# Expert slots of three sizes laid end to end, and the modulation's bias as one row

## The diff under test

The slots come in lanes of 32. Ranks 2 to 5 get 192 slots (six lanes), ranks 0, 1 and 6 to 31 get 128, ranks 32 to 63 get 64. They are laid end to end over 50 passes in an order that keeps the experts for a pass near their mean, so an expert may begin in the middle of a pass and end in the next. The overflow loop of each engine is entered only if there are overflow blocks. The bias of layer 0's modulation is loaded as one row ahead of the weights and added by a small matmul in the accumulation of each chunk; the two loads that spread it over 128 partitions are gone, and the addition of VectorE becomes a copy.

```diff
--- before.py
+++ after.py
@@ -44,11 +44,9 @@
 ROUTED_SCALE = 2.5
 
 RING = 4
-CYCLES = E // RING
-NP = 3 * CYCLES
-NS = 2 * CYCLES
+LANE = 32
+LANES = P // LANE
 OVER = 34
-NBLK = NP + OVER
 FEW = 8
 PK = 4
 CG = 6
@@ -59,23 +57,37 @@
 R_MASK, R_COS, R_SIN, R_END = 0, 384, 640, 896
 
 
-def rank_of(q):
-
-    cycle, part = divmod(q, RING)
-    return 2 * cycle + part if part < 2 else NS + 2 * cycle + part - 2
-
-
-def lane_of(q):
-
-    cycle, part = divmod(q, RING)
-    if part < 2:
-        return 3 * cycle + part, 0, P
-    return 3 * cycle + 2, 64 * (part - 2), 64 * (part - 1)
+def load_order():
+
+    sizes = [4] * 2 + [6] * 4 + [4] * 26 + [2] * 32
+    free = {s: [r for r in range(2, E) if sizes[r] == s] for s in (6, 4, 2)}
+    left = [[6, 2]] * 4 + [[4]] * 26 + [[2, 2]] * 14
+    order, lanes = [(0, 4), (1, 4)], 8
+    while left:
+        even = E / sum(sizes)
+        group = min(left, key=lambda g: (abs(len(order) + len(g) - (lanes + sum(g)) * even), len(g)))
+        left.remove(group)
+        order += [(free[s].pop(0), s) for s in group]
+        lanes += sum(group)
+    return order
+
+
+ORDER = load_order()
+FIRST = [sum(s for _, s in ORDER[:q]) for q in range(E + 1)]
+NP = FIRST[E] // LANES
+NBLK = NP + OVER
 
 
 def lanes_of(n):
 
-    return [(q, *lane_of(q)[1:]) for q in range(E) if lane_of(q)[0] == n]
+    owner = [next(q for q in range(E) if FIRST[q] <= n * LANES + a < FIRST[q + 1]) for a in range(LANES)]
+    size = next(s for s in (4, 2, 1) if all(len({*owner[a:a + s]}) == 1 for a in range(0, LANES, s)))
+    return [(owner[a], a * LANE, (a + size) * LANE) for a in range(0, LANES, size)]
+
+
+def last_pass(q):
+
+    return (FIRST[q + 1] - 1) // LANES
 
 
 def constants():
@@ -88,10 +100,9 @@
     g = np.arange(GROUPS)
     small[:, C_LT:C_LT + 64] = (g[None, :] < g[:, None]).reshape(1, 64)
     for q in range(E):
-        n, lo, hi = lane_of(q)
-        small[:, C_RANK + q] = rank_of(q)
-        small[:, C_BASE + q] = n * P + lo
-        small[:, C_CAP + q] = hi - lo
+        small[:, C_RANK + q] = ORDER[q][0]
+        small[:, C_BASE + q] = FIRST[q] * LANE
+        small[:, C_CAP + q] = ORDER[q][1] * LANE
     e = np.arange(E)
     key = np.where(e < 2, 4096.0 * (2 - e), 0.0) - e / 128.0
     small[:, C_KEY:C_KEY + E] = key[None, :]
...
+        BMOD = [HT[0:1, :, :].rearrange("p k t -> p (k t)"), A(80, 2 * D, 1)]
         MODC = A(112, 2 * D)
         CX = A3(64, NC, D)
         HC = A3(72, NC, D)
@@ -327,14 +339,14 @@
 
 
         def sp_setup(sp):
+            sp.dma_start(BMOD[0], b_mod[0:1, 0:4 * D]).then_inc(sem("bmod_in"), 16)
+            sp.dma_start(BMOD[1], b_mod[0:1, 4 * D:6 * D]).then_inc(sem("bmod_in"), 16)
             sp_dense(sp, 0)
             sp.dma_start(ccol[:, 0:8], c.rearrange("a (p k) -> p (a k)", k=KD)).then_inc(sem("consts_in"), 16)
             sp.dma_start(ccol[:, 8:16], c_ctx.rearrange("(p k) -> p k", k=KD)).then_inc(sem("consts_in"), 16)
             sp.dma_start(K[:, :], c_small).then_inc(sem("consts_in"), 16)
             for n in range(1, SLOTS):
                 sp_dense(sp, n)
-            sp.dma_start(MODR[:, :], b_mod[0:1, :].to_broadcast([P, 6 * D])).then_inc(sem("bmod_in"), 16)
-            sp.dma_start(MODC, b_mod[0:1, 0:2 * D].to_broadcast([P, 2 * D])).then_inc(sem("bmod_in"), 16)
 
         def sp_layer0(sp):
             sp.dma_start(X[:, :, :], x[0].rearrange("(m p) d -> p m d", p=P)).then_inc(sem("x_in"), 16)
@@ -385,11 +397,13 @@
 
             return 2 * n if n < 4 else n + 4
 
-        def pe_lanes(pe, bank, w, done):
+        def pe_lanes(pe, bank, w, done, bias=None):
 
             for step in range(2):
                 for lane in range(4):
                     k = 2 * lane + step
+                    if bias is not None and (step, lane) == (1, 0):
+                        pe.matmul(ps[0:32, bank, :], ones[0:1, 0:32], bias, start=False, stop=False)
                     mm = pe.matmul(ps[32 * lane:32 * lane + 32, bank, :], cpad[:, k, :], w[:, k, :],
                                    start=step == 0, stop=step == 1)
             mm.then_inc(sem(done), 1)
@@ -398,11 +412,13 @@
 
 
             pe.wait_ge(sem("consts_made"), 6)
+            pe.wait_ge(sem("bmod_in"), 32)
 
             def rows(n):
                 w_wait(pe, W_MOD[0][n])
                 wait(pe, "mod_rows_out", n if n >= 2 else 0)
-                pe_lanes(pe, 6 + n % 2, W(W_MOD[0][n], KD, 512), "mod_rows_mm")
+                row = BMOD[n // 8][:, n % 8 * 512:n % 8 * 512 + 512]
+                pe_lanes(pe, 6 + n % 2, W(W_MOD[0][n], KD, 512), "mod_rows_mm", row)
                 used(pe, "mod_rows_mm", n + 1)
 
             def spread(n):
@@ -464,12 +480,11 @@
         MOD_0 = [(n, dst) for n in range(12) for dst in ([MODR, MODC] if n < 4 else [MODR])]
 
         def dve_mod(dve, steps):
-            dve.wait_ge(sem("bmod_in"), 32)
             for t in steps:
                 n, dst = MOD_0[t]
                 dve.wait_ge(sem("mod_mm"), t + 1)
                 d = dst[:, n * 512:(n + 1) * 512]
-                dve.tensor_tensor(d, ps[:, mod_bank(t), :], d, ALU.add).then_inc(sem("mod_add"), 1)
+                dve.tensor_copy(d, ps[:, mod_bank(t), :]).then_inc(sem("mod_add"), 1)
             dve.wait_ge(sem("mod_add"), t + 1)
 
 
@@ -1001,14 +1016,14 @@
                 if q == 3:
                     sp.wait_ge(sem("dense_used"), W_SH[l] + 1)
                 if q >= RING:
-                    sp.wait_ge(sem(f"gu_m_{l}"), lane_of(q - RING)[0] + 1)
+                    sp.wait_ge(sem(f"gu_m_{l}"), last_pass(q - RING) + 1)
                 if q not in ids:
                     ids[q] = sp_expert_id(sp, l, q)
                 sp_gate_up(sp, l, ids[q], q % RING)
 
             def down(q):
                 if q >= RING:
-                    sp.wait_ge(sem(f"y_mm_{l}"), 2 * lane_of(q - RING)[0] + 2)
+                    sp.wait_ge(sem(f"y_mm_{l}"), 2 * last_pass(q - RING) + 2)
                 sp_down(sp, l, ids[q], q % RING)
 
             sp.wait_ge(sem("dense_used"), W_OUT[l][1] + 1)
@@ -1032,7 +1047,7 @@
                 down(q - 1)
             down(E - 1)
             sp.wait_ge(sem("tables"), 3 * l + 3)
-            sp.wait_ge(sem(f"y_mm_{l}"), 2 * lane_of(E - 2)[0] + 2)
+            sp.wait_ge(sem(f"y_mm_{l}"), 2 * last_pass(E - 2) + 2)
             sp.dma_start(WSD, ws_down[l].rearrange("(p k) n -> p k n", k=2)).then_inc(sem("ws_in"), 16)
             nov = sp_nov(sp, l)
 
@@ -1050,8 +1065,9 @@
 
         def over_loop(eng, nov, pair):
 
-            with eng.Fori(0, FEW // 2) as i:
-                pair(i)
+            with eng.If(nov > 0):
+                with eng.Fori(0, FEW // 2) as i:
+                    pair(i)
             with eng.If(nov > FEW):
                 with eng.Fori(FEW // 2, OVER // 2) as i:
                     pair(i)
@@ -1286,7 +1302,7 @@
 
         def pe_gate_up(pe, l, n, p, lanes):
             pe.wait_ge(sem(f"xt_out_{l}"), n * 2 + 2)
-            for s, turn, lo, hi in lanes:
+            for s, turn in {s: turn for s, turn, lo, hi in lanes}.items():
                 pe.wait_ge(sem(f"wgu{s}_{l}"), turn * 32)
             for k in range(KD):
                 for s, turn, lo, hi in lanes:
@@ -1341,7 +1357,7 @@
             def over(i):
                 for p in range(2):
                     n, q = i * 2 + p + NP, 1 - p
-                    block = [(OVER_SLOT[p], i + CYCLES + 1, 0, P)]
+                    block = [(OVER_SLOT[p], i + E // RING + 1, 0, P)]
                     with pe.If(nov > i * 2 + p):
                         pe_gate_up(pe, l, n, p, block)
                         with pe.If(nov > i * 2 + p + 1):
```

## The computation

```python
N_EXPERTS, TOP_K, D_EXPERT, MOE_BLOCK = 64, 8, 256, 128

# every layer
m = jax.nn.silu(c) @ w_mod[i] + b_mod[i]
sh1, sc1, g1, sh2, sc2, g2 = jnp.split(m, 6)     # layer 0 also for c_ctx
h = rmsnorm(x, norm_g[i, 0]) * (1.0 + sc1) + sh1
x = x + g1 * mixer(h)
h2 = rmsnorm(x, norm_g[i, 1]) * (1.0 + sc2) + sh2
x = x + g2 * moe(h2)

def moe(h, ...):                                  # h: 512 x 1024, float32
    scores = jax.nn.sigmoid(h @ w_router)
    # best 8 of 64 experts for each token, out of the best 4 groups of 8
    # weights: scores of the eight, normalised, x 2.5
    # each expert, on its own tokens:
    a = jax.nn.silu(xb @ w_gate[e]) * (xb @ w_up[e])   # 1024 -> 256
    y = (a @ w_down[e]) * wt[:, None]                  # 256 -> 1024
    # routed = sum over the 8; plus one shared expert
```

## Baseline

| what | value |
|---|---|
| median of three runs | 2525.41 us |
| the profiled execution, its own time / its span | 2511.41 / 2509.6 us |
| granted TensorE clock, mean | 0.941 |
| 0 to 100 us: TensorE busy / DMA | 49.57 us / 380 GB/s |
| 380 to 1150 us: TensorE busy / DMA | 715.09 us / 321 GB/s |
| 1700 to 2400 us: TensorE busy / DMA | 650.91 us / 345 GB/s |
| DMA in the middle of the expert stages (62.7 us slices) | 377 to 421 GB/s |
| gate-up activations (L1362) | 101, two layers |

### Its profile

One profiled execution on the slowest core, in us unless ns is written; L12 is line 12 of the kernel. 1 busy time (PEld: TensorE's weight loads), 2 busy tenths in 40 slices (PEclk: granted clock), 3 DMA queues, 4 the chain that ended last, 5 costly groups with the idle time before them and its releaser, 6 DMA issues.

```text
span 2509.6 us, 21984 instructions
## 1 busy us (share of the span) xinstructions
PE 2239.7 (89%) x7676; PEld 1077.5 (43%) x7676; DVE 857.8 (34%) x1446; ACT 442.3 (18%) x880; POOL 236.5 (9%) x220
## 2 busy tenths in 40 slices
PE   3798889989999999986779999999799999999956
PEld 1444445544444444433335445445444444444422
DVE  1524443553111111110468668664431111111105
ACT  1103332111111111111122212111011111111111
POOL 0000000011111111110001000000021111111100
PEclk8899888989999999997889999999899999999978
DMA  9623441349999999965731111033499999999747
GB/s 378 247 97 114 142 146 62 134 192 399 421 414 414 394 392 383 382 269 211 265 126 46 47 34 46 0 113 134 158 391 421 410 402 405 386 377 400 286 187 254
DMA packets 156872, 632.19 MB, mean 252 GB/s; under 512 B 22985, under 2 KB 44609, under 8 KB 105058
## 3 DMA queue, kind: packets, MB, share of 16 engines
q1 hardware_dynamic: 127684, 563.72, 57.5%
q0 software_dynamic: 29088, 67.16, 6.8%
HBM read 610.32 MB, written 59.27 MB: 267 GB/s over the span
## 4 chain that ended last, share of the span: by engine, by line
PE 58%; DMA 27%; DVE 8%; issue 3%; SPq 2%; ACT 1%; POOLq 0%; POOL 0%; DVEq 0%; ACTq 0%; PEldq 0%
DMA arena<-in_w_up 21%; PE ps L1293 16%; PE ps L1312 8%; PE ps L1751 5%; PE ps L854 4%; PE ps L551 3%; PE ps L1803 3%; PE ps L1824 2%; PE ps L1284 2%; PE ps L744 2%; PE ps L1560 2%; DMA arena<-h_rows,arena 1%; PE ps L393 1%; PE ps L1245 1%; DMA features_major<-expert_rows 1%
## 5 line engine op out<-in xcount | busy, mean ns | idle before, releaser
L1293 PE MATMUL ps<-arena 128*64 128x512 f32 (+1 forms) x1616 | 504.5, 611 | 46.9 <-DMA arena<-in_w_up 43.1
L1312 PE MATMUL ps<-arena 128*128 128x512 f32 (+1 forms) x1064 | 369.0, 599 | 4.8 <-ACT arena L1366 3.3
L1293 PEld LDWEIGHTS ps<-arena 128*64 128x64 f32 (+1 forms) x1616 | 196.8, 161 | 309.6 <-issue 307.0
L1416 DVE TENSOR_TENSOR arena<-arena,ps 128x256 f32<-128x256 f32 x101 | 61.8, 612 | 723.9 <-ACT arena L1362 723.9
L1460 POOL DMA_INDIRECT arena<-h_rows,arena x101 | 102.9, 1018 | 1324.9 <-DVEq L1185 677.9
L1293 PE MATMUL ps<-modulation_rows,arena 128*128 128x512 f32 x512 | 225.1, 592 | 0.1
L1312 PEld LDWEIGHTS ps<-arena 128*128 128x128 f32 (+1 forms) x1064 | 135.0, 165 | 168.5 <-issue 166.6
L1422 DVE COPY arena<-ps 128x512 f32<-128x512 f32 x101 | 69.9, 692 | 302.0 <-PE ps L1312 302.0
L1751 PE MATMUL ps<-features_major,arena 128*128 128x512 f32 x384 | 167.8, 593 | 0.0
L1362 ACT ACTIVATE arena<-ps 128x256 f32<-128x256 f32 x101 | 38.9, 385 | 728.0 <-PE ps L1293 728.0
L1284 PE MATMUL ps<-constants,arena 128*128 128x128 f32 x808 | 111.0, 282 | 42.2 <-DMA arena<-h_rows,arena 42.2
(11 more groups left out here) (304 smaller groups left out, 2148.5 us busy)
## 6 DMA issues: line engine op xcount, KB each, us to landing
arena<-in_w_down SPq DMA_DIRECT2D x133, 1024.0 KB, 19.0
arena<-in_w_gate SPq DMA_DIRECT2D x101, 1024.0 KB, 10.4
arena<-in_w_up SPq DMA_DIRECT2D x101, 1024.0 KB, 20.1
arena<-in_w_mod SPq DMA_DIRECT2D x24, 2048.0 KB, 9.9
modulation_rows<-in_w_gate SPq DMA_DIRECT2D x32, 1024.0 KB, 12.2
modulation_rows<-in_w_up SPq DMA_DIRECT2D x32, 1024.0 KB, 23.1
features_major<-expert_rows SPq DMA_DIRECT2D x44, 512.0 KB, 5.1
arena<-in_w_in_c SPq DMA_DIRECT2D x12, 1024.0 KB, 5.3
```

Of the source, the lines that this page charges most:

```text
L1293: mm = pe.matmul(ps[lo:hi, 2 + p, :].rearrange("p (h f) -> p h f", h=2), EXT[p][:, k, lo:hi], WGU[s][:, :, k, :], start=k == 0, stop=k == ...
L1312: mm = pe.matmul(ps[lo:hi, 5 + h, :], EAT[p][:, k, lo:hi], WD[s][:, k, h * 512:(h + 1) * 512], start=k == 0, stop=k == 1)
```

## Measured

The kernel now needs 4.1% less time.

The changed kernel takes 2423.84 us (median of four runs, 2423.08 to 2427.03); the kernel before takes 2526.74 us over the same comparison (four runs, 2524.22 to 2530.51). The ratio is 0.9594, with a 95% interval of 0.9577 to 0.9611: 102.9 us less. The forecast was 2441 us, with a range of 2412 to 2476 us.

A forecast was written before the change was run, and what follows sets the result against it. TensorE and the DMA were taken to limit the expert stages almost together. 2525 - 110 (overflow) + 30 (passes) + 6 (exposed loads) - 10 (opening) = 2441 us, range 2412 to 2476 us.

The forecast's parts named there:

- the five blocks: Behind the regular passes, three overflow blocks in layer 0 and two in layer 1; removing them takes 110 us off.
- the guess that the blocks came from experts above 128 tokens: Expert stages: three experts over 128, maximum likely under 192, so 192 slots for ranks 2 to 5 remove most or all blocks.
- the four added passes: Both expert stages: four more passes are 47 us of TensorE, charged at 30 us.
- the waits they fill: Expert stages: added work fills part of TensorE's 43.1 us of waits for weights, as the weight bytes don't change.
- 11.70 us for every pass of the new layout: Expert stages: TensorE runs one pass of 128 slots every 11.70 us, used to cost the four more passes.
- What came into the open: Shared expert's down weights and next modulation rows, hidden under the overflow before, become exposed: about 6 us more.
- The opening: Before the fourth modulation chunk, one 24 KB bias row replaces two broadcasts of 4.2 MB: 10 us off.

## Afterwards

### Why the prediction was right, and where it missed

**The main cause: the overflow blocks are gone.** The forecast was that the five blocks of 128 slots behind the regular passes, with their weights loaded a second time, cost 67 us in layer 0 and 43 us in layer 1, and that 192 slots for the four fullest experts behind experts 0 and 1, which always come first, would remove them. Measured in the traces, the stretch from the last regular result to the combination fell from 67.4 to 1.9 us and from 45.7 to 1.7 us, 109.5 us together against the forecast 110. With the new slots alone, on the old bias, the ratio to the kernel before was 0.965 (0.9587 to 0.9713), against 0.9594 for the whole change. With the 50 passes kept but every expert capped at 128 slots, all five blocks came back (53 and 52 gate-up activations where the changed kernel has 50 and 50), and the kernel took 2521.1 us, a ratio to the kernel before of 0.9986 (0.9947 to 1.0025), where the changed kernel takes 2423.84 us. That rules out that the even spread of the experts over the passes is the gain. Since the cap touches only the four experts with 192 slots, it also confirms the guess that the blocks came from experts above 128 tokens, and that 192 slots hold them; it was an argument from the mean of 64 tokens and the count of blocks, and could have been wrong.

**Why a block is so dear.** A regular pass took 11.70 us; an overflow block took 22 to 23 us (67.4 us for three, 45.7 us for two). TensorE was busy 43.5 of the 67.4 us. The timeline of TensorE at the start of the first block of the kernel before:

```profile
1136.87 1.97 PE L1284 MATMUL ps<-constants,arena 128*128 128x128 f32 x8 [11.83 <-DMA arena<-h_rows,arena]
1139.70 9.54 PE L1293 MATMUL ps<-arena 128*128 128x512 f32 x16 [0.87 <-DVE arena L1411]
```

TensorE idled 11.83 us before the rows of the first block came, and then ran its 16 gate-up matmuls in 9.54 us where a pass with its rows and weights ready took 7.03 us. Before the third block it idled another 7.26 us for rows. The granted clock was 1.00 from 1100 to 1123 us, 0.66 in the stretch with the long wait (1123 to 1137 us) and 0.71 in the one behind it (1137 to 1150 us). So the matmuls behind the wait were slower, but that makes 2.5 us of the first block, while TensorE was idle 23.9 us in the three. The Trainium skill ("TensorE: Matmul & The Clock Gate", section "HAM oscillation — how this bites in real kernels") describes this, a wait for data that drops the clock for the work behind it; the trace agrees by the 9.54 us and the clock of 0.71 after the wait.

**The term that was mis-sized: the four added passes.** The forecast charged 30 us, 47 us of TensorE time less a guess for the waits they fill. The regular passes grew by 8.5 us in layer 0 and 5.0 us in layer 1, 13.5 us. The step that failed was the size of the part that the waits absorb: the forecast saw the 43.1 us of waits for weights and that the DMA and TensorE were nearly level, but let the new work fill only 17 us of them. With part of the down weights not loaded, so that nothing waits, the two layouts take 549.0 and 573.1 us in layer 0 and 548.7 and 572.8 us in layer 1. So two passes cost 24.1 us in a stage on TensorE, the waits cost the old layout 25.5 and 28.0 us (574.5 - 549.0, 576.7 - 548.7) and the new one only 9.9 and 8.9 us: 34.7 us of the 48.2 us were absorbed, twice what the forecast let them fill. The bytes set much of the time in which a stage can end: from 540 to 1130 us the DMA moved 224.55 MB before and 222.83 MB after, and at the 401 to 404 GB/s of the middle of the stage that takes, as an estimate from these figures, some 555 us in either kernel. The 13.5 us are no fixed price: with the use of the slots capped at 128, the same 50 passes took only 577.5 and 578.2 us, 4.5 us more than the old layout in all.

The listed waits for weights understate what they cost. TensorE in the old layout waited this long in the two stages, then in the new layout:

```profile
PE ps L1293 <- DMA arena<-in_w_up: 22.7, 10, 3.3
PE ps L1293 <- DMA arena<-in_w_up: 20.4, 12, 3.5
```

```profile
PE ps L1309 <- DMA arena<-in_w_up: 4.6, 3, 3.5
PE ps L1309 <- DMA modulation_rows<-in_w_up: 3.5, 3, 1.9
...
PE ps L1309 <- DMA arena<-in_w_up: 4.9, 4, 2.7
PE ps L1309 <- DMA modulation_rows<-in_w_up: 3.6, 3, 1.6
```

In layer 1 of the old layout that is 20.4 us of idle time against a loss of 28.0 us. Most of the rest is matmuls that ran slower right behind a wait:

```profile
1962.98 8.78 PE L1293 MATMUL ps<-arena 128*64 128x512 f32 x32 [2.37 <-DMA arena<-in_w_up]
...
2112.26 7.09 PE L1293 MATMUL ps<-arena 128*64 128x512 f32 x32 [2.83 <-DMA arena<-in_w_up]
```

Four such groups of 32 took 8.78 us and not 7.09 us in layer 1, 6.8 us together, and one in layer 0. The granted clock was 1.00 from 1955 to 1962 us and 0.83 from 1962 to 1972 us. Not every wait had this behind it, as the second row shows.

**A pass with two experts costs what a pass with one does.** The forecast took 11.70 us for every pass of the new layout. In the trace before, 32 gate-up matmuls of 64 columns for two experts took 7.09 us and 16 of 128 columns for one expert 7.03 us, so the pairs ran side by side. The Trainium skill ("TensorE: Matmul & The Clock Gate", section "Part 3: Packing small matmuls — row/col tiling") says that matmuls on different tiles of the array run at the same time; the trace agrees by these two numbers.

**What came into the open.** The forecast said 6 us for loads that had hidden under the overflow. In layer 0 the time from the start of the combination to the first row statistics grew from 30.9 to 37.7 us, 6.8 us. It was 29.5 to 31.6 us in all four executions with overflow blocks and 36.8 to 37.9 us in all four without. The load of the next modulation rows was issued at 1157.8 us before, 33 us ahead of the combination, and at 1135.0 us after, behind its start at 1133.7 us:

```profile
1157.75 0.34 SPq L1996 DMA_DIRECT2D modulation_rows<-modulation  x1
1196.37 1.75 SPq L1525 DMA_DIRECT2D features_major<-expert_rows  x4
...
1134.95 0.34 SPq L2012 DMA_DIRECT2D modulation_rows<-modulation  x1
1146.34 1.75 SPq L1541 DMA_DIRECT2D features_major<-expert_rows  x4
```

The first loads of the experts' result rows followed the start of the combination by 5.6 us before and 12.6 us after, 7.0 us later, about the growth. Layer 1, which has no load of modulation rows, shows none (31.4 and 31.7 us). No run moved this load by itself.

**The opening: borne out where it was made, not shown in the end time.** The forecast took 10 us off because the bias no longer stands, spread over 128 partitions (4.2 MB), ahead of the fourth chunk of modulation weights. The wait of 11.16 us vanished and the opening ended at 89.2 us instead of 98.4 us. But the first gate-up result of layer 0 came at 548.9 us in both traces: the attention between ran at a granted clock of 0.77 instead of 0.82 from 210 to 420 us. With the bias row alone on the old slots the kernel took 2518.28 us against 2519.95 us, a ratio of 0.9976 with an interval of 0.9935 to 1.0018; with the slots alone on the old bias 2425.42 us, 1.6 us over the changed kernel by the medians of two comparisons and 14 us by their ratios, with an interval of 16 us to either side. The forecast carried a gain at 98 us through to the end at an unchanged clock, and in the two traces that step did not hold. What the row is worth in the end time stays open: neither nothing nor the full 9 to 10 us is excluded. Whether the row brings the lower clock stays open too: three of four executions with the row alone had 0.75 to 0.77, three with the spread bias alone 0.80 to 0.82 and one with both 0.79, but one with the row had 0.85.

**The sum.** 2441 us was forecast and 2423.84 us measured, 17 us less. The passes account for 16.5 us of it (30 against 13.5). The opening's 10 us, not seen in the traces, go the other way, and the profiled execution of before, 15 us under its median, leaves about as much that the ledger of the two traces cannot place.

### What to carry to other kernels

Count the executions of a line against the fixed number of its loop before costing a change: 101 activations where 2 x 48 are fixed named the 110 us. Regular padded work that is pipelined under a DMA stream that is already nearly full was cheap here (13.5 us for four passes, 48.2 us where the DMA did not limit), while a block in a serial tail with its own loads cost 22 to 23 us. A gain at the start of a kernel counts only if the stages behind it keep their clock, so measure it by itself in the end time.

### What the runs showed of the hardware

The granted clock of the attention part, with its many short waits, differed between executions from 0.75 to 0.85, and its time with it, from 464.3 to 445.7 us. Whole runs scatter too: the kernel before took between 2502.47 us, at a mean granted clock of 0.945, and 2543.94 us, at 0.925. That the attention part makes a large share of this is likely by the 18.6 us between its extremes, but only one execution of the kernel before was traced. A local gain of 9 us cannot be judged from one profile of each kernel here.

In the expert stages the DMA stream held 401 to 404 GB/s in both layouts while two passes more ran in each, and with 31.5 MB less to load in a stage TensorE was busy 400 of 400 us in the middle of both stages.
